# A hybrid mixer and grouped MoE layer: long convolution ahead of the gated one, earlier mean and variance, more banks for the input transposes, the head on three engines

**Profiler page.** How to read it: one execution, slowest core, us unless ns; L and a number is a source line. 1 busy time by engine, 2 the same in 40 slices (tenths; PEclk the granted TensorE clock), 3 DMA queues, 4 the chain that set the end, 5 groups by cost and what they waited for, 6 DMA issues and landing times.

```text
span 1833.4 us, 22531 instructions
## 1 busy us (share of the span) xinstructions
PE 1556.5 (85%) x6596; PEld 1174.7 (64%) x6597; DVE 1230.1 (67%) x1772; ACT 761.9 (42%) x827; POOL 671.5 (37%) x441
## 2 busy tenths in 40 slices
PE   2998999899979986940499999999999999999930
PEld 1886765775658543430387878787787878787720
DVE  4598678957876965354165956568743656597858
ACT  2322212211212011130266866577654566688823
POOL 4470322122301130317454735354232545473615
PEclk9999999999989987955699999999999999999975
DMA  5978641843155412013378987779944777899974
GB/s 221 366 264 328 203 171 69 266 151 134 53 178 209 157 63 75 23 69 139 83 255 270 368 295 241 247 264 368 378 139 129 256 249 276 269 369 367 380 236 191
DMA packets 132521, 401.87 MB, mean 219 GB/s; under 512 B 9584, under 2 KB 11120, under 8 KB 123632
## 3 DMA queue, kind: packets, MB, share of 16 engines
q1 hardware_dynamic: 110544, 324.20, 47.7%
q0 software_dynamic: 14992, 51.45, 11.4%
q10 hardware_dynamic: 6944, 25.69, 3.5%
HBM read 323.13 MB, written 78.71 MB: 219 GB/s over the span
## 4 chain that ended last, share of the span: by engine, by line
PE 61%; DVE 21%; DMA 7%; issue 6%; POOL 3%; ACT 2%; ACTq 0%; DVEq 0%; POOLq 0%; SPq 0%
PE bank L559 8%; PE bank L658 7%; PE bank L656 7%; DVE bank L990 7%; PE bank L657 7%; PE bank L522 5%; PE bank L524 5%; PE bank L523 5%; PE bank L693 4%; PE bank L694 4%; PE bank L698 3%; DMA piece<-in_w_down 3%; DVE w_lo L1224 2%; POOL token_lists L1388 2%; DMA piece<-in_w_gate 2%
## 5 line engine op out<-in xcount | busy, mean ns | idle before, releaser
L1224 DVE TENSOR_TENSOR w_lo<-piece,w_hi 128x2048 fp32r<-128x2048 f32 x192 | 426.1, 2284 | 1.4 <-ACT w_hi L876 1.0
L876 ACT ACTIVATE w_hi<-piece 128x2048 fp32r<-128x2048 f32 x192 | 361.5, 1911 | 25.7 <-DMA piece<-in_w_down 16.0
L656 PE MATMUL bank<-w_hi,xT_hi 128*128 128x512 f32 x736 | 287.4, 391 | 1.8 <-DVE xT_lo L1228 1.8
L658 PE MATMUL bank<-w_hi,xT_lo 128*128 128x512 f32 x736 | 287.6, 391 | 0.0
L657 PE MATMUL bank<-w_lo,xT_hi 128*128 128x512 f32 x736 | 287.3, 390 | 0.0
L559 PE MATMUL bank<-wout,yT 128*128 128x512 f32 x512 | 225.2, 599 | 13.4 <-issue 13.3
L990 DVE SCALAR_TENSOR_TENSOR bank<-vbuf,par,bank 128x512 f32<-128x512 f32 x348 | 231.7, 748 | 0.1
L522 PE MATMUL bank<-hT_hi,wsp 128*128 128x512 f32 x544 | 217.4, 400 | 3.0 <-DVE hT_lo L973 3.0
L524 PE MATMUL bank<-hT_hi,wsp 128*128 128x512 f32 x544 | 212.8, 391 | 0.0
L523 PE MATMUL bank<-hT_lo,wsp 128*128 128x512 f32 x544 | 212.4, 390 | 0.0
L559 PEld LDWEIGHTS bank<-wout,yT 128*128 128x128 f32 x512 | 97.5, 192 | 132.8 <-issue 131.4
(11 more groups left out here) (182 smaller groups left out, 2324.5 us busy)
## 6 DMA issues: line engine op xcount, KB each, us to landing
piece<-in_w_gate SPq DMA_DIRECT2D x64, 1024.0 KB, 8.8
piece<-in_w_up SPq DMA_DIRECT2D x64, 1024.0 KB, 11.2
piece<-in_w_down SPq DMA_DIRECT2D x64, 1024.0 KB, 13.0
wsp<-w_in_split SPq DMA_DIRECT2D x51, 1024.0 KB, 4.9
w_in_split<-wsp SPq DMA_DIRECT2D x17, 1024.0 KB, 5.5
res<-in_w_in SPq DMA_DIRECT2D x17, 512.0 KB, 8.2
xin<-in_x SPq DMA_DIRECT2D x16, 512.0 KB, 6.2
h_scratch<-xin ACTq DMA_DIRECT2D x16, 512.0 KB, 6.8
```

What stands on the lines that cost most here:

```text
L656: T.matmul(bank, lhs_hi, rhs_hi, start=start, stop=False)
L658: return T.matmul(bank, lhs_lo, rhs_hi, start=False, stop=stop)
L876: A.activation(w_hi[p][:], piece[p][:], ACT.Copy).then_inc(S["w_hi_done"], 1)
L1224: V.tensor_tensor(w_lo[p][:], piece[p][:], w_hi[p][:].bitcast(F32), ALU.subtract).then_inc(S["w_lo_done"], 1)
```

**Timings so far.**

| | us |
|---|---|
| median of 3 runs (lowest, highest) | 1837.67 (1837.21, 1839.57) |
| the profiled execution, its own time | 1835.45 |
| its span in the profile | 1833.4 |
| TensorE matmuls busy in the span | 1556.5 (85%) |
| VectorE busy | 1230.1 (67%) |
| ScalarE busy | 761.9 (42%) |
| GpSimd busy | 671.5 (37%) |
| mean granted TensorE clock | 0.932 |

**Computes.**

```python
h = layer_norm(x, ln_in_g, ln_in_b)                       # x: (2048, 1024) float32
z = h @ w_in                                              # 1024 x 2176, columns of three mixers
a_gate_b, a_gate_c, a_val, b_val, b_gate, p_in = split(z) # 384 x5, 256
y_a = a_gate_b * causal_depthwise_conv(a_gate_c * a_val, conv_a_w)        # 3 taps
v = causal_depthwise_conv(b_val * sigmoid(b_gate), conv_b_w) + conv_b_b   # 31 taps
y_b = silu(layer_norm(v, ln_conv_g, ln_conv_b))
y_c = multiscale_pool(p_in, pool_w, pool_scale)           # windows 2, 4, 8, 16
h = layer_norm(alpha * h + concat(y_a, y_b, y_c) @ w_out, ln_mix_g, ln_mix_b)
expert_idx, gates = shared_router(h, router_w, router_b)  # best of 8 groups, top 2 of its 4 experts
f = grouped_moe(h, expert_idx, gates, w_gate, w_up, w_down)               # 32 SwiGLU experts, width 512
out = layer_norm(alpha * h + f, ln_ffn_g, ln_ffn_b)
```

**Change tried.** The kinds b, gate, a of the projection tiles get one order for all chunks but the first. On VectorE the long convolution of a chunk is finished first, then come the next chunk's statistics, the centring, the 3-tap convolution and the gain; more taps are done ahead of the pooling windows (TAPS_EARLY). Mean and variance stand behind earlier tiles. The transposes of x rotate over six banks in chunk 0 and three in chunk 1, and the first projection of these chunks waits for each low part by itself. In chunk 0 ScalarE writes the normalised halves to PSUM, VectorE multiplies all by the gain and adds the bias of tiles 2 and 3, GpSimd that of tiles 0 and 1. Behind the last chunk the mean comes ahead of the routing tiles and the variance behind the first of them. The inverse square root works in place in PSUM. The input transposes and the routing transposes get semaphores of their own.

```diff
--- before
+++ after
@@ -41,14 +41,12 @@
 RING = 3
 RAW = 4
-TAPS_FIRST = (4, 14)
-TAPS_EARLY = (0, 0, 0, 14)
-TAPS_MIX = (None, (1, 2, 4, 6, 8, 10, 11, 13), (1, 2, 4, 6, 8, 10, 11, 13), (16, 18, 20, 22, 25, 27, 29, 31))
-TAPS_LN = 6
-MEAN_AT = (None, 9, 7, 5)
-VAR_AT = (None, 11, 10, 7)
-X_FILL = (0, 4, 8, 16)
-R_FILL = (12, 20, 24, 28)
+TAPS_FIRST = (4, 16)
+TAPS_EARLY = (0, 3, 10, 20)
+TAPS_MIX = (None, (4, 5, 7, 8, 10, 11, 12, 13), (10, 11, 12, 14, 15, 16, 17, 18), (21, 23, 25, 27, 29, 31, 31, 31))
+MEAN_AT = (None, 7, 6, 4)
+VAR_AT = (None, 10, 8, 6)
+NORM_AT = (None, 9, 6)
 EPS = 1e-5
 ALPHA = 2.0 ** 0.25
@@ -132,22 +130,19 @@
 Z_GATE = [("gate", t, 0, 4 * TA + TP + t) for t in range(TA)]
 Z_FIRST = Z_B + Z_POOL + Z_A + Z_GATE
-Z_NEXT = Z_POOL + Z_A + Z_B + Z_GATE
-Z_LAST = Z_POOL + Z_GATE + Z_B + Z_A
-Z_ORDER = (Z_FIRST, Z_NEXT, Z_NEXT, Z_LAST)
-FIRST_KIND = ("b", "a", "a", "b")
+Z_NEXT = Z_POOL + Z_B + Z_GATE + Z_A
 
 
 def z_tile(c, m):
-    return Z_ORDER[c][m]
+    return (Z_FIRST if c == 0 else Z_NEXT)[m]
 
 
 def pair_number(c, kind, t):
-    return t + (0 if kind == FIRST_KIND[c] else TA)
+    return t + (0 if kind == "b" else TA)
 
 
 def after_z(c, kind, t, second=0):
-    return c * NZ + [z[:3] for z in Z_ORDER[c]].index((kind, t, second)) + 1
+    return c * NZ + [z[:3] for z in (Z_FIRST if c == 0 else Z_NEXT)].index((kind, t, second)) + 1
 
 
...
@@ -350,8 +344,10 @@
         return dp[:].rearrange("p a (k n) -> p (a k) n", n=P) if c < 2 else xin[:, i, :].rearrange("p (k n) -> p k n", k=KD)
 
+    X_BANKS = ((2, 3, 4, 5, 6, 7), (3, 4, 2), (0, 1), (0, 1))
+
     def x_bank(c, j):
-        return j % 2
+        return X_BANKS[c][j % len(X_BANKS[c])]
 
     def route_bank(c, half):
...
@@ -494,15 +490,17 @@
             def x_transposes(c, js):
                 pe.wait_ge(S["h_ready"], (c + 1) * TPC)
-                wait(pe, "z_evac", c * NZ)
-                if c == 1:
-                    pe.wait_ge(S["yc_done"], TP)
+                if c >= 2:
+                    pe.wait_ge(S["z_evac"], c * NZ)
                 for j in js:
-                    ready, free = (("tA_ready", "tA_free"), ("tB_ready", "tB_free"))[j % 2]
-                    wait(pe, free, X_FILL[c] + j // 2)
+                    held = j - len(X_BANKS[c])
+                    if held >= 0:
+                        pe.wait_ge(S["x_low"], c * KD + held + 1)
+                    elif x_bank(c, j) == pool_bank(0, 0) and c == 1:
+                        pe.wait_ge(S["yc_done"], TP)
                     for i in range(TPC):
                         last = T.transpose(psum[x_bank(c, j)][:, i * P:(i + 1) * P], xin[:, i, j * P:(j + 1) * P], ident)
-                    last.then_inc(S[ready], 1)
+                    last.then_inc(S["x_turned"], 1)
 
             def projection(c, m):
@@ -512,13 +510,14 @@
                     pe.wait_ge(S[f"win_ld{s}"], 16 * ring_loads(g))
                 wait(pe, "z_evac", g - 1)
-                if m < 2:
-                    pe.wait_ge(S["tA_free"], X_FILL[c] + KD // 2)
-                    pe.wait_ge(S["tB_free"], X_FILL[c] + KD // 2)
+                if m == 0 and c >= 2:
+                    pe.wait_ge(S["x_low"], (c + 1) * KD)
                 if m == 1 and c > 0:
                     pe.wait_ge(S["yc_done"], c * TP)
                 hi, lo, bank = wsp[s][:, 0], wsp[s][:, 1], psum[g % 2][:]
                 for k in range(KD):
+                    if m == 0 and c < 2:
+                        pe.wait_ge(S["x_low"], c * KD + k + 1)
                     T.matmul(bank, hi[:, k, :], hT_hi[:, k, :], start=(k == 0), stop=False)
                     T.matmul(bank, hi[:, k, :], hT_lo[:, k, :], start=False, stop=False)
...
@@ -619,12 +617,12 @@
                         x_transposes(c + 1, (2 * i, 2 * i + 1))
                 pool_maps(c)
+            channel_mean(NC - 1)
             for i in range(TPC):
                 route_transposes(NC - 2, i)
                 route_logits(NC - 2, i)
-                if i == 1:
-                    channel_mean(NC - 1)
-            channel_variance(NC - 1)
+                if i == 0:
+                    channel_variance(NC - 1)
             for i in range(3):
                 mix(NC - 1, i)
@@ -753,16 +751,22 @@
                     A.activation(yT[:, 2 * TA + t, :], psum[pool_bank(c, t)][:], ACT.Copy, scale=par_col(PS0 + t)).then_inc(S["yc_done"], 1)
 
+            def norm_first(i):
+                act.wait_ge(S["ln_stat"], 1)
+                for half in range(2):
+                    A.activation(psum[2 * i + half][:], xin[:, i, half * 512:(half + 1) * 512], ACT.Identity,
+                                 bias=nmr[:, 0, i:i + 1], scale=rstd[:, 0, i:i + 1]).then_inc(S["norm0"], 1)
+
             def norm_in(c, i):
                 act.wait_ge(S["ln_stat"], c + 1)
                 A.activation(xin[:, i, :], xin[:, i, :], ACT.Identity, bias=nmr[:, 0, i:i + 1], scale=rstd[:, 0, i:i + 1]).then_inc(S["norm1"], 1)
 
             def hT_high(c, j):
-                act.wait_ge(S[("tA_ready", "tB_ready")[j % 2]], X_FILL[c] + j // 2 + 1)
+                act.wait_ge(S["x_turned"], c * KD + j + 1)
                 A.activation(hT_hi[:, j, :], psum[x_bank(c, j)][:], ACT.Copy).then_inc(S["hT_high"], 1)
 
             def store_h(c, i):
-                act.wait_ge(S["h_ready"], c * TPC + i + 1)
+                act.wait_ge(S["h_ready"], c * TPC + (i + 1 if c > 0 else TPC))
                 A.dma_start(h_dram[c * CHUNK + i * P:c * CHUNK + (i + 1) * P, :], xin[:, i, :]).then_inc(S["h_st"], 16)
 
...
@@ -796,7 +800,7 @@
             A.dma_start(acc_dram[SEQ:SEQ + P, :], x[0:P, :]).then_inc(S["acc_pad"], 16)
             for i in range(TPC):
-                norm_in(0, i)
+                norm_first(i)
             for m in range(RING):
                 split_win(m)
@@ -826,8 +830,9 @@
                             route_copy(c - 2, m // 2)
                             store_h2(c - 2, m // 2)
-                    if c + 1 < NC and 5 <= m < 5 + TPC:
-                        norm_in(c + 1, m - 5)
+                    if c + 1 < NC and NORM_AT[c] <= m < NORM_AT[c] + 2:
+                        norm_in(c + 1, 2 * (m - NORM_AT[c]))
+                        norm_in(c + 1, 2 * (m - NORM_AT[c]) + 1)
                     if m == VAR_AT[c] - 1:
                         squares(c - 1)
@@ -846,14 +851,16 @@
                 norm_mix(c - 1, 2)
                 pool_scales(c)
-            norm_mix(NC - 2, 3)
             for i in range(TPC):
                 route_copy(NC - 2, i)
                 store_h2(NC - 2, i)
+                if i == 0:
+                    squares(NC - 1)
                 logits_copy(NC - 2, i)
+                if i == 0:
+                    norm_mix(NC - 2, 3)
                 if i == 2:
-                    squares(NC - 1)
-            conv_b_sigmoid(NC - 1)
+                    conv_b_sigmoid(NC - 1)
             norm_mix(NC - 1, 0)
             norm_mix(NC - 1, 1)
...
@@ -963,15 +973,29 @@
                 V.scalar_tensor_tensor(nmr[:, 0, :], mv[:, 0, :, 0], -1.0, rstd[:, 0, :], ALU.mult, ALU.mult).then_inc(S["ln_stat"], 1)
 
+            def affine_first():
+                for i in range(TPC):
+                    for half in range(2):
+                        cols, bank = slice(half * 512, (half + 1) * 512), psum[2 * i + half][:]
+                        dve.wait_ge(S["norm0"], 2 * i + half + 1)
+                        V.tensor_tensor(xin[:, i, cols] if i < 2 else bank, bank, rowp[:, 0, cols], ALU.mult).then_inc(S["scaled0"], 1)
+                    if i >= 2:
+                        for half in range(2):
+                            cols, bank = slice(half * 512, (half + 1) * 512), psum[2 * i + half][:]
+                            dve.wait_ge(S["scaled0"], 2 * i + half + 1)
+                            last = V.tensor_tensor(xin[:, i, cols], bank, rowp[:, 1, cols], ALU.add)
+                            if half == 1:
+                                last.then_inc(S["h_ready"], 1)
+
             def gain_in(c):
                 for i in range(TPC):
-                    dve.wait_ge(S["norm1"], c * TPC + i + 1)
+                    dve.wait_ge(S["norm1"], (c - 1) * TPC + i + 1)
                     V.tensor_tensor(xin[:, i, :], xin[:, i, :], rowp[:, 0, :], ALU.mult).then_inc(S["scaled1"], 1)
 
             def hT_low(c, j):
                 dve.wait_ge(S["hT_high"], c * KD + j + 1)
                 V.tensor_tensor(hT_lo[:, j, :], psum[x_bank(c, j)][:], hT_hi[:, j, :].bitcast(F32),
-                                ALU.subtract).then_inc(S[("tA_free", "tB_free")[j % 2]], 1)
+                                ALU.subtract).then_inc(S["x_low"], 1)
 
             def conv_b(c, taps):
@@ -1050,8 +1074,7 @@
                 ch = n_ch
                 dve.wait_ge(S["var_ready"], c + 1)
-                wait(dve, "logits_ready", min(c, 2) * TPC)
-                rsqrt(ch, rs[:, 0, 0:CHUNK], rs[:, 1, 0:CHUNK], rt, psum[VAR][:])
```

(63 more changed lines are left out.)

**Forecast.** The prediction took the mixer as bound by TensorE, with only waits and the start to win: 14.0 + 3.5 + 16 + 16.5 = 50 us, so 1837.7 - 50 = 1788 us, range 1776 to 1806.

**Effect.** The kernel now needs 3.0% less time.

| | before | after |
|---|---|---|
| median, us (lowest, highest) | 1837.44 (1836.44, 1839.57) | 1782.52 (1780.95, 1784.91) |
| the profiled execution, us; its span | 1835.45; 1833.4 | 1784.91; 1783.1 |
| mean granted clock of TensorE | 0.932 | 0.939 |

The kernel is faster by 54.9 us: the ratio is 0.9701 with a 95% interval of 0.9684 to 0.9718.

A forecast was written before the change was run, and what follows sets the result against it.

The forecast's parts named there:

- Head: Start through chunk 0's first projection: last normalised tile 5.3 us earlier, projection ending 8.7 us sooner after transposes start; 14.0 us.
- the sum: Savings forecast ahead of the expert stage: 14.0 + 3.5 + 16 + 16.5 = 50 us.
- First chunk boundary: From pooled maps to the next projection, 11.9 us before: three banks and interleaving give back about 3.5 us.
- Middle: TensorE's two waits for the long convolution, 19.0 us, vanish; some 3 us lost at the last output product; net 16.
- the 3 us stall: Last chunk: early taps and pooling keep VectorE about 15 us past the last projection; output product waits for banks.
- Tail: Last pooled maps to last output product: 52.5 us becomes 36, routing tiles at 5 to 7 us setting pace; 16.5 saved.
- The slow side: Early taps delay gated convolution and norm; three middle chunks each stall TensorE 15 to 20 us: about 1845 us; slower 0.03.

**Why the forecast of 1788 us held, and which of its steps did not.**

The main cause of the 54.9 us is that TensorE no longer waits for the long convolution and its normalisation. Before, it waited 6.9 us and 12.1 us for the long convolution, whose mean it forms, in chunks 2 and 3; the changed kernel waits in neither, and the two chunks are 23.9 us shorter. The tail, from the last pooled maps to the last output product, gives 19.6 us more: before, TensorE stood 13.3 us in it while VectorE finished the normalisation. The head, up to the pooled maps of chunk 0, gives 11.4. With the order on VectorE alone put back the waits return (11.7 and 7.0 us) and the kernel took 1806.7 us, 24 more; with the tap lists alone put back 1792.9, 10 more; with the order of the tail alone put back 1798.5, 16 more; with the first chunk's normalisation alone put back 1791.2, 9 more (6.3 in its trace, 1.3 of them a table load that only this run has); with the banks alone put back 1783.9, 1.4 more, which is within the noise. Together these are some 61 us, more than the 54.9, so the parts overlap. The places of mean and variance and the order of the projection tiles were not tried alone.

Step by step:

- Head, 14.0 us forecast, 11.4 measured. The last normalised tile was put at 27.5 us and came at 26.6. The halves in PSUM took VectorE 0.7 us a pass beside a working GpSimd, whereas before four tiles in SBUF took it 8.9 us and GpSimd 12.1. The part that was mis-sized is what follows: the first projection was to end 7.8 us after the first transpose, instead of 16.5. It ended 12.0 us after it, and in the kernel before 18.7. The 16.5 holds only for a first projection at full speed. In the kernel before its first ten matmuls start 0.43 us apart or more, and those from 48.2 us on 0.23 apart (rows below); in the changed kernel it is the transposes that start 0.21 us apart until 32.5 us and 0.11 from there on, which costs nearly 3 us. With the banks alone put back the first projection again starts 11.0 us after the first transpose, as before, but runs 0.23 apart almost from its start. So, as far as these traces can show, some 2 us of the head's 11.4 belong to the one profiled execution of the kernel before and not to the change. The projection also stands behind all transposes in TensorE's order: it starts at 33.0 us and the last low part is done at 34.8, so following the low parts one by one brought at most 1.8 us. And TensorE now waits 1.2 us for GpSimd's split of the weights, a term that the sum did not have.
- First chunk boundary, 3.5 us forecast, 0.2 measured, and 2.6 lost behind it. This step failed. The sum counted only the transposes and the low parts, which did get faster; it put the next wait in line at nothing. The 1 MB of projection weights stands behind the 4 MB load of output weights and landed 22.5 us after its issue (5.5 us is the median of these loads). TensorE waited 3.9 us for it, and then ran at half its clock until about 145 us. With the 4 MB load cut up and moved later the kernel took 1775.0 us, 7.5 us less than the changed kernel, and the boundary 7.5 us against 11.9 before: the 3.5 us were there to be had.
- Middle, 16 us forecast, 23.9 measured. The mechanism was right, the size too small twice over: a removed wait of 6.9 us shortened its chunk by 8.8 and one of 12.1 by 15.0, since the slow matmuls behind a wait went with it (the mean took 4.47 and 5.19 us, now 2.82); and the 3 us stall that I had expected at the last chunk's output product did not come. VectorE freed the first bank at 591.1 us, and TensorE needed it at 591.5, so this was close.
- Tail, 16.5 us forecast, 19.6 measured. The pace is not set by the routing tiles, as I had it, but by VectorE's chain of centring, 3-tap convolution and inverse root up to 658 us; the fourth routing tile waits 5.95 us for ScalarE, which is held by the sigmoid of that chain.
- Nothing was won or lost in the expert stage: 1117.5 us against 1115.3, within what runs of one kernel differ by.
- The slow side, three middle chunks each stalled by 15 to 20 us, did not come: between 140 and 630 us TensorE has no wait in the changed kernel.

The misses partly cancel (2.6 and 5.9 us too much, 7.9 and 3.1 us too little): up to the last output product 52.5 us were saved in the two traces where 50 were forecast. The medians differ by 2.4 us more than that, which no stage of the traces shows. That 1782.5 came so near to 1788 is thus in part luck: of the four terms only the tail and the head came within a fifth of their size.

TensorE's first projection in the kernel before, where its spacing changes from 0.43 to 0.23 us:

```profile
47.47 0.63 PE L524 MATMUL bank<-hT_hi,wsp 128*128 128x512 f32 x1
47.90 0.46 PE L522 MATMUL bank<-hT_hi,wsp 128*128 128x512 f32 x1
48.19 0.40 PE L523 MATMUL bank<-hT_lo,wsp 128*128 128x512 f32 x1
48.43 0.40 PE L524 MATMUL bank<-hT_hi,wsp 128*128 128x512 f32 x1
```

TensorE's clock after the wait at the boundary, in the windows of the changed kernel (stretch, length, busy time of PE, PEld, DVE, ACT, POOL, granted clock, DMA share, GB/s):

```profile
136.00:139.60 3.60, 0.00 (x0) 0.00 (x0) 3.60 (x6) 0.40 (x1) 0.00 (x0) 0.82 1.02 421
139.60:142.00 2.40, 2.33 (x6) 1.84 (x7) 2.40 (x5) 0.00 (x0) 0.00 (x0) 0.50 1.00 416
142.00:144.00 2.00, 2.00 (x6) 1.61 (x5) 2.00 (x4) 0.00 (x0) 0.00 (x0) 0.50 0.23 94
144.00:146.00 2.00, 2.00 (x8) 1.55 (x8) 2.00 (x4) 0.00 (x0) 0.00 (x0) 0.71 0.00 0
146.00:148.00 2.00, 2.00 (x10) 1.66 (x9) 2.00 (x4) 0.02 (x1) 0.00 (x0) 1.00 0.00 0
```

While TensorE stood idle the granted clock fell, and the work ran at 0.50, the lower level of 1.2 GHz, until about 145.2 us (from the 0.71 of that stretch); the number of matmuls in equal stretches goes from 6 to 10 when it is back at 2.4 GHz. The Trainium skill, "TensorE: Matmul & The Clock Gate", section "What's actually happening", says that the default state is throttled and activity releases the throttle; by that rule a wait costs more than its length, and the trace agrees: 5.5 us of work at half speed behind a wait of 3.9.

**What to carry to other kernels.**

When one engine is the bound of the loop, look for the in-order work that the other engine does ahead of what the bound waits for, and put that first; here the order alone was worth 24 us. Count a wait of TensorE of several microseconds at its length plus two to three for the clock that comes back late, as it was here behind waits of 3.9 to 12.1 us. Before sizing a faster producer, ask which wait is next in line at that place, transfers included: a large load that is needed late should not be issued ahead of a small one that is needed now, and here this was worth 7.5 us.

**What the runs showed of the hardware.**

- With waits of 6.9 and 12.1 us removed, chunks became 8.8 and 15.0 us shorter; after a wait of 11.7 us brought back, the granted clock was 0.68 on average for the next 8 us.
- At the start of an execution the granted clock of the views says nothing. The trace's records of the clock begin with a change to the full level, at 32.5 us in the changed kernel and 48.0 us in the kernel before, and the views give 1.00 for the time ahead of it. The starts of the matmuls show the lower level there: transposes go from 0.21 to 0.11 us apart at 32.5 us, projection matmuls from 0.43 to 0.23 apart at 48.0.
- This first change comes at different times. In five traces whose first transpose starts at 26.6 to 26.8 us it came between 29.5 and 32.5 us, and the pooled maps of chunk 0 between 126.8 and 128.0 in the same order.
- VectorE slows beside GpSimd only in some forms. Four tiles of 1024 columns with both inputs in SBUF took 8.9 us beside GpSimd's additions in the head before, and 4.6 us from 200.2 us on, where GpSimd had only a 90-column copy; the copy itself lasted 4.6 us. Halves with one input in PSUM took 0.69 us each beside GpSimd's additions. The Trainium skill, "GPSIMD Engine Reference", section "1. Specifications", names contention with VectorE instructions that have two SBUF inputs; the traces agree.
- The 3-tap convolution, whose six multiply-adds read two SBUF tensors each, takes 8.2 us in the tail beside GpSimd's gain and bias, and 4.1 us where GpSimd was idle, as in the tail before (693.6 us). Two of the six take 2.8 us, about as long as the GpSimd instruction beside each, and the other four 0.75. They lie on the chain of the tail; up to 4 us are to be had there, an estimate from these rows that was not tried:

```profile
642.78 2.84 DVE L1033 SCALAR_TENSOR_TENSOR yT<-ubuf,par,yT 128x512 f32<-128x512 f32 x1
645.55 2.83 DVE L1033 SCALAR_TENSOR_TENSOR yT<-ubuf,par,yT 128x512 f32<-128x512 f32 x1
...
642.21 2.87 POOL L1356 TENSOR_TENSOR res<-res,rowp 128x1024 f32<-128x1024 f32 x1 [10.09 <-ACT res L774]
645.16 2.67 POOL L1358 TENSOR_TENSOR res<-res,rowp 128x1024 f32<-128x1024 f32 x1
```
